# Weight chunks in HBM as two blocks of half rows: 256 pieces of 4096 B a transfer in place of 128 of 8192 B

### Which function is being tuned?

```python
def layer(h, qpos, past, norm_g, w_in, w_uq, ..., w_o_a, w_o_b, w_out):
    xn = rmsnorm(h, norm_g)
    aq, ak, av, agate, iq, ik, iw, cq, ckv, kr, bgate, mg = split_proj(xn @ w_in)   # w_in 2048 x 9872
    ...                                            # rotary positions
    o_a = dsa_attend(aq, ak, av, iq, ik, iw, ...)  # indexer, top-k keys, 8 heads
    y_a = (o_a * jax.nn.silu(agate)) @ w_o_a       # 1024 x 2048
    cq = rmsnorm(cq, q_norm_g)
    qb = jnp.einsum('btc,chd->bthd', cq, w_uq)     # 512 x 8 x 192
    ...
    o_b = mla_attend(q_nope, q_rope, ckv, kr, w_uk, w_uv, ...)
    y_b = (o_b * jax.nn.silu(bgate)) @ w_o_b       # 1024 x 2048
    g = jax.nn.sigmoid(mg)
    m = g[..., :D_MODEL] * y_a + g[..., D_MODEL:] * y_b
    return h + m @ w_out, ...                      # 2048 x 2048
```

### Which lines change?

The host stores every chunk as two blocks, one behind the other: the first holds the first half of each partition's row, the second the second halves. The transfer reads both blocks and writes each half to its old place in the slot, so SBUF holds the same bytes at the same addresses as before. TensorE's index is only adapted to the new shape. The halved pieces are 4096 B, 4224 B for `cq` and 1024 B for `wlast`.

```diff
@@ SyncE, the loop over the chunks
                 src = d[f"w_{name}"][c]
-                sp.dma_start(ring[:, i % RING, 0:src.shape[1]], src).then_inc(landed[i % RING], 16)
+                sp.dma_start(ring[:, i % RING, 0:2 * src.shape[2]].rearrange("p (h n) -> p h n", h=2),
+                             src.rearrange("h p n -> p h n")).then_inc(landed[i % RING], 16)
@@ TensorE, taken()
-                k = d[f"w_{name}"].shape[2] // width
+                k = 2 * d[f"w_{name}"].shape[3] // width
@@ host, weight_chunks()
-    return chunks
+
+    def row_halves(c):
+
+        n, _, width = c.shape
+        return np.ascontiguousarray(c.reshape(n, P, 2, width // 2).transpose(0, 2, 1, 3))
+
+    return {name: row_halves(c) for name, c in chunks.items()}
```

### Where does the old version spend its time?

How to read it: one execution, slowest core, us unless ns; L and a number is a source line. 1 busy time by engine, 2 the same in 40 slices (tenths; PEclk the granted TensorE clock), 3 DMA queues, 4 the chain that set the end, 5 groups by cost and what they waited for, 6 DMA issues and landing times.

```text
span 390.5 us, 4149 instructions; the slowest of 8 cores (388.2 to 390.5 us)
## 1 busy us (share of the span) xinstructions
PE 314.2 (80%) x1710; PEld 164.1 (42%) x1710; DVE 112.9 (29%) x315; ACT 68.9 (18%) x148; POOL 4.0 (1%) x15
## 2 busy tenths in 40 slices
PE   0685989999699999997968999998555767786564
PEld 0644576568688473432314446642111112332222
DVE  1979345311333796002300130087000100100002
ACT  3942022220333004221130112010020000000002
POOL 1000000000000000002000000000000000000000
PEclk9998999999899999999999999899999899899998
DMA  7999999999999999999999999999999999999981
GB/s 197 290 337 341 340 341 328 347 337 345 346 334 340 342 333 328 337 347 337 339 350 344 330 341 323 352 342 343 319 344 332 341 341 326 355 342 329 336 285 35
DMA packets 19914, 126.87 MB, mean 325 GB/s; under 512 B 2620, under 2 KB 3582, under 8 KB 5176
## 3 DMA queue, kind: packets, MB, share of 16 engines
q1 hardware_dynamic: 19008, 125.49, 94.9%
q10 hardware_dynamic: 888, 1.12, 1.0%
HBM read 126.14 MB, written 0.46 MB: 324 GB/s over the span
## 4 chain that ended last, share of the span: by engine, by line
DMA 56%; PE 31%; DVE 9%; ACT 2%; SPq 1%; issue 1%; DVEq 0%; ACTq 0%
PE ps L314 14%; DMA ring<-in_w_kv 14%; DMA ring<-in_w_wo 14%; DMA ring<-in_w_wout 13%; DMA ring<-in_w_mg 12%; DMA x_raw<-in_x_own 4%; PE ps L329 2%; PE ps L330 2%; PE ps L331 2%; DVE w_lo L889 1%; DVE x_all L912 1%; DVE work L1062 1%; ACT x_all L679 1%; DVE stat L1061 1%; PE ps L615 1%; PE ps L637 1%
## 5 line engine op out<-in xcount | busy, mean ns | idle before, releaser
L314 PE MATMUL ps<-ring,x_own 128*64 128x512 f32 (+2 forms) x576 | 127.3, 582 | 13.0 <-DMA ring<-in_w_mg 11.1
L314 PEld LDWEIGHTS ps<-ring,x_own 128*64 128x64 f32 x576 | 40.9, 138 | 81.5 <-issue 56.9
L329 PE MATMUL ps<-x_hi,w_hi 128*128 128x288 f32 x144 | 45.9, 319 | 19.7 <-DVE x_lo L897 13.1
L330 PE MATMUL ps<-x_lo,w_hi 128*128 128x288 f32 x144 | 45.0, 312 | 0.0
L331 PE MATMUL ps<-x_hi,w_lo 128*128 128x288 f32 x144 | 45.0, 312 | 0.0
L329 PEld LDWEIGHTS ps<-x_hi,w_hi 128*128 128x128 f32 x144 | 29.6, 206 | 24.4 <-issue 19.5
L637 PE MATMUL ps<-ring,m_t 128*64 128x512 f32 (+1 forms) x180 | 29.7, 465 | 12.6 <-DMA ring<-in_w_wout 12.6
L664 ACT CAST w_hi<-ring 128x512 fp32r<-128x512 f32 x36 | 19.6, 617 | 69.9 <-DMA ring<-in_w_kv 62.4
L889 DVE TENSOR_TENSOR w_lo<-ring,w_hi 128x512 fp32r<-128x512 f32 x36 | 22.5, 687 | 30.2 <-ACT w_hi L664 30.2
L330 PEld LDWEIGHTS ps<-x_lo,w_hi 128*128 128x128 f32 x144 | 29.6, 205 | 0.0
L331 PEld LDWEIGHTS ps<-x_hi,w_lo 128*128 128x128 f32 x144 | 29.4, 204 | 0.0
(11 more groups left out here) (276 smaller groups left out, 247.5 us busy)
## 6 DMA issues: line engine op xcount, KB each, us to landing
ring<-in_w_mg SPq DMA_DIRECT2D x32, 1024.0 KB, 21.8
ring<-in_w_wo SPq DMA_DIRECT2D x16, 1024.0 KB, 26.6
ring<-in_w_wout SPq DMA_DIRECT2D x15, 1024.0 KB, 25.6
ring<-in_w_kv SPq DMA_DIRECT2D x9, 1024.0 KB, 23.6
ring<-in_w_iq SPq DMA_DIRECT2D x8, 1024.0 KB, 23.6
ring<-in_w_aq SPq DMA_DIRECT2D x8, 1024.0 KB, 21.5
ring<-in_w_ag SPq DMA_DIRECT2D x8, 1024.0 KB, 19.9
ring<-in_w_bg SPq DMA_DIRECT2D x8, 1024.0 KB, 14.2
```

Source lines behind the costliest of these rows:

```text
L314: last = nc.tensor.matmul(ps[64 * half:64 * half + 64, n % 2, 0:cols.stop - cols.start], x_own[:, k, :], w[:, i, cols], start=k == 0, stop ...
L329: nc.tensor.matmul(out, w_hi[:, k, :], x_hi[:, k, :], start=k == 0, stop=False)
L330: nc.tensor.matmul(out, w_hi[:, k, :], x_lo[:, k, :], start=False, stop=False)
```

### How fast was the old version?

| what | before |
|---|---|
| time, median of 3 runs | 399.17 us (398.89 to 399.3) |
| span of the profiled execution, slowest core | 390.5 us |
| spans of the 8 cores | 388.2 to 390.5 us |
| PE busy | 314.2 us (80%) |
| DVE busy | 112.9 us (29%) |
| ACT busy | 68.9 us (18%) |
| DMA | 19914 packets, 126.87 MB, mean 325 GB/s |
| HBM read | 126.14 MB |
| packets under 8 KB | 5176 |
| a weight chunk, from issue to landing | medians of 14.2 to 26.6 us by name |

### Did it help?

Slower: a run takes 2.4% more time than it did.

The changed kernel takes 408.17 us (median of 4 runs, 407.83 to 412.44) against 399.24 us, a ratio of 1.0238 with a 95% interval of 1.0201 to 1.0275: slower by about 9 us, outside the range that was predicted. The profiled execution took 407.83 us. Some executions of each kernel show a lower granted clock on some cores and take some per cent longer; medians take in all executions, while ratios and their intervals leave the clearly longer ones out.

A forecast was written before the change was run, and what follows sets the result against it. The prediction took the kernel to be bound by its transfers: 399.2 us, plus 0 for an unchanged rate and at most 0.4 us for the last chunks' shorter pieces, gave 399.6 us, range 398.0 to 406.0.

The forecast's parts named there:

- the term for the rate: Weight stream: the transfer rate stays unchanged with halved pieces, a term of 0.
- The rival: Weight queue: each packet costs about 13 ns beyond its bytes, 12 us in all, 411 us; chance of slower 0.38.
- a doubled issue: SyncE's issue of weight transfers: 0.33 us where a chunk takes 3.1 us, so even twice as long stays hidden.

### Why was the prediction wrong?

**What held.** It was forecast that the transfers bound the kernel and that the change could act only through their rate. That was so: from 200 to 240 us the DMA engines are at a share of 1.00 before and after, and the rate went from 337 to 327 GB/s in the two profiled executions.

**The step that failed.** The prediction said that an engine's time for a packet is time spent waiting for HBM, so that halving the piece halves it, and put the term for the rate at 0. In its place: a packet has a price of its own of about 9 ns. The median packet of 8192 B takes 309 ns and that of 4096 B takes 159, so the same bytes cost 318. The change adds 952 packets on each engine, and 952 x 9 ns = 8.6 us; the time rose by 8.9 us (399.24 to 408.17). **The main cause of the slowdown is this price for each packet**, on engines that have no idle time to hide it in. With the 4096 B pieces kept but each row whole in HBM again, the kernel still took 1.0209 of the time of the kernel before; with 8192 B pieces read in turn from blocks 512 KB apart it took 0.9996; with 2048 B pieces, three times as many packets added, the loss was 23.4 us in place of 8.2.

**Why the waiting did not absorb it.** An 8192 B packet takes 384.3 ns in the mean and 309 in the median, so some 75 ns are stalls. The prediction took all of an engine's time for such a wait, so that a price of 9 ns would vanish in it. With the pieces halved the same bytes take 392.0 ns (the changed kernel on another chip) or 393.1 ns (rows whole), of which 318 is two medians and again 74 to 75 the stalls; in the first profile of the changed kernel the stalls are 81 ns, with 2048 B pieces 82. The wait is paid on top of the packets' own time and not instead of it. The Trainium skill, "DMA: Bandwidth & Descriptors", section "Where 436 GB/s comes from", says that for reads from HBM the HBM side binds, at about 358 GB/s a core. Taken as the only limit of the stream, that rule would have left the time unchanged. The runs disagree with that use of it: on one chip, 8192 B pieces moved 339 GB/s from 200 to 240 us and 4096 B pieces 332, both below that figure.

**The evidence that misled.** The last 4 us of the weight stream moved 243 GB/s at a share of 0.67, which was scaled to 363 GB/s against 337 for 8192 B pieces and read as "no price to be seen". That compared two stretches that differ in more than the piece. The packets of that window show it: 358 of 2048 B, which took 85.4 ns in the mean and so hardly stalled, and 29 of 8192 B. With the whole stream in 2048 B pieces their mean is 104.5 ns. In the same trace a 2048 B packet has a median of 84 ns; four of them are 336 ns against 309 ns for one of 8192 B. Packets of different sizes in one trace, compared by their medians, gave the price before the change was made.

**The rival was right and set too high.** The strongest way to the slower side took about 13 ns a packet from the second queue's mean (888 packets in 1.0% of the engines' time) and came to 12 us and 411 us. Mechanism and sign were right; the price is 9 ns and the time was 408.17 us. That share is printed to a tenth, and the mean of a small queue holds stalls too, which a median leaves out. The chance of 0.38 for slower, and a range that ended at 406.0 us, gave this too little weight.

**The issue.** It was said that even a doubled issue would stay hidden. It grew from 0.33 to a median of 2.5 us, nearly eight times, so the forecast had its size wrong, but it did stay hidden: the DMA engines kept a share of 1.00, and landing still took 22.9 us in the median (23.1 before). With at most 6 chunks in flight the issue takes 0.37 us, and the short pieces still cost 1.4% (1.0363 against 1.0221 for the kernel before with that limit). In a stretch where no issue was held, 130 to 155 us, two kernels with the same issue time of 0.54 us on the same chip moved 326 to 332 GB/s a core with 4096 B pieces and 335 to 343 with 8192 B ones. So no part of the loss is seen to belong to the held issue.

**Open.** The slowest core's span in the profiled executions grew by 15.5 us (390.5 to 406.0), the device time by 8.9 us. The packets of the weight queue account for 13.6 us of it: over all cores they take 371.0 us an engine before and 384.6 us after. Of that 8.6 us are the price; the rest can be put down to longer stalls, since a 4096 B packet has a mean of 199.5 ns in that profile and of 196.0 ns in that of the same kernel on another chip, where the sum is 378.1 us. There is a sign that the profile of the kernel before is of a faster chip or execution than its times: the time of every other profiled execution is 1.8 us above its slowest span, and here 399.2 us stand against 390.5. The time of that execution is not on record, so this stays open. The ratios, 1.0238 on the first chip and 1.0229 on the other, do not hang on it. The fall from 337 to 327 GB/s is 3%, more than the time rose; 339 against 332 GB/s, with 8192 B and 4096 B pieces on one chip, is the better pair.

### What carries over to other kernels?

When a kernel streams from HBM with its DMA engines at a share of 1.00, count packets as well as bytes: here each packet cost an engine about 9 ns, so 4096 B pieces were 2% slower than 8192 B ones and 2048 B pieces 6% slower. Read the price from the medians of packets of different sizes in the trace before, and not from the rates of two different stretches. Where a row lies in HBM, and in which order rows are read, mattered far less than how long each contiguous piece is.

### What did the runs show of the hardware?

- A packet's median time on the weight queue is a line in its size, the same in all traces wherever there are over a thousand of a size: 27 ns for 512 B, 46 for 1024, 84 for 2048, 159 for 4096, 178 for 4608, 309 for 8192. The slope is 27.3 B/ns an engine, 437 GB/s over 16 engines; what each packet adds is about 9 ns. The Trainium skill, "DMA: Bandwidth & Descriptors", section "Where 436 GB/s comes from", gives 435 GB/s for the fabric; the slope agrees.
- The Trainium skill, "DMA: Bandwidth & Descriptors", section "Specifications", asks for at least 512 B a transfer for line rate. Here 4096 B pieces still lost 2.1 to 2.4% against 8192 B, so for a stream that is never idle that is no point from which longer pieces bring nothing.
- SyncE's issue of a 1 MB transfer took 0.33 us with 128 pieces. With 256 it took 0.37 us while at most 6 chunks were in flight (96 pieces an engine), and a median of 2.5 us with up to 9 (144 pieces). With 128 pieces and up to 9 chunks (72 pieces an engine) it was not held.
- Stalls come in few packets: 79% of the 4096 B packets of the changed kernel lie within 2 ns of the median of 159 ns, while the mean is 199.5 ns.
